# Logarithm, scan and exponentials tile by tile, and gamma's power in the rotary tables

## Chip, cores and metric

The kernel runs on the 8 cores of one Trainium2 chip. Each core takes one of eight prompts (2048 tokens) and 16 of 128 sample sequences (8 tokens each), with no exchange between cores. The metric is device time of the slowest core in microseconds.

## What is computed

A decoder layer: RMSNorm, one projection to eight blocks of 512 columns, two kinds of head with a state that is carried along the tokens, an output projection, and an MLP with squared ReLU. Cut to what the change touches:

```python
# retention heads: rotary q and k, scalar decay gamma_h = 1 - 2^(-5-h)
b = cumsum(log_g)                       # in a chunk
A = (q k^T) * exp(b_t - b_s), t >= s
o = A v + (q * exp(b)) S
S = S * exp(b_last) + (k * exp(b_last - b))^T v
o_r = o * rsqrt(mean(o*o) + 1e-6) * ret_norm_w * silu(rg)
# HGRN2 heads: f = lb + (1-lb) sigmoid(hf), k = 1 - f, log_g = log f per channel, same recurrence
```

## The kernel before

A core has 17 tiles of 128 tokens: 16 of the prompt, one with the samples. The mixer runs first, step by step; then six blocks of the output projection and MLP. The kernel writes the order of every engine's queue by hand, with semaphores between them; no planner moves anything.

In the mixer, step s (2 to 16) projects tile s and works off the recurrence of tile j = s - 2. TensorE's list for a step is eight units of the projection (`proj`) and, between them, the small products of tile j: `qk_transposes`, `kt_transposes`, `scores_ret`, `scores_hg`, `update_ret`, `out_ret`, `update_hg`, `h_transposes` (of tile s + 2), `sums_ret`, `out_hg`, `sums_hg`. Four of the column blocks are projected channel by token, two tiles at a time: an even step computes the forget gates (block 5) and HGRN queries (4) of tiles s and s + 1, an odd step the two output gates (3, 7) of s - 1 and s. The last four units are query, key and value of retention (0, 1, 2) and HGRN's value (6), in every step for tile s alone. Units write three PSUM banks in turn, so the first unit of a step waits until VectorE has read the retention key (the sixth unit) of the step before, and the third one until ScalarE has copied `vph` (the eighth).

ScalarE has two function tables: the step's SiLU and tanh come first, then a table load, and then squares, logarithms and exponentials. For the forget gates of tile i, `log_f` takes the logarithm (line 1585), VectorE `scan`s it (line 1271), `exp_f` takes the end factors (1594) and two exponentials (1595, 1597), and VectorE makes `kt_qt` from them (ktP, line 1280, and qtP, 1285). An even step does this for tile s, and also the logarithm, scan and exponentials of tile s + 1, the latter at its end. An odd step thus only has `kt_qt` to do. Between these stand the root of the retention's sums (`rstd_ret`: 1623 logarithm, 1625 exponential), which releases `sums_hg`, and the square of x for a later tile (`square_x`, 1539).

Rotary: VectorE multiplies the projection in PSUM by cosine and sine (lines 1251 and 1252, for query and for key), and GpSimd takes difference and sum of halves (619, 620). The power of gamma isn't in the query: keys' side carries gamma^-(t+1) in `values_ret`, the queries are left without gamma^(t+1), and as the norm of the output removes a factor, only epsilon must be scaled. This is done by a product of ones with a table `epsr` (line 851), added to the sums of squares. GpSimd also decays both states (636, 641), multiplies outputs with their norm (647, 653), and issues, at the end of steps 2 to 10, two DMAs each that stage w_up, w_out and w_down in bf16 in DRAM.

SyncE's queue holds the loads of x and of the cos/sin tables `cs` (two tiles a piece, two buffers): `load_x_mixer(i)` waits until tile i - 2 is normed, `load_cs(p)` until the key rotary of tile 2p - 3, an odd one, is done; the load of x for the odd tile 2p + 1 stands behind it.

Of the kernel before, what the change touches and what calls it, by code (L numbers as in the profile page):

```python
# [8 lines left out]
F32 = mybir.dt.float32  # L9
# [6 lines left out]
NT = 17  # L16
# [55 lines left out]
def build_nc():  # L72
# [22 lines left out]
    epsr_d = din("epsr", [2, 2, 512], BF16)  # L95
# [3 lines left out]
    gtab_d = din("gtab", [128, 2, 2, 4])  # L99
# [13 lines left out]
    with ExitStack() as ctx:  # L113
# [6 lines left out]
        gtab = A("gtab", [2, 2, 4], F32)  # L120
        masks = A("masks", [4, 128], BF16)
        nwT = A("nwT", [2], F32)
        epsr = A("epsr", [2, 512], BF16)
# [145 lines left out]
        d_gt = sem("d_gt")  # L269

# [105 lines left out]
        NCST = 4  # L376
# [47 lines left out]
        def _(sp):  # L424
# [28 lines left out]
            load_cs(0)  # L453
            for n in range(6, 10):
                load_win(n)
            load_x_mixer(2)
            load_consts(((gtab, gtab_d),), d_gt)
# [6 lines left out]
            sp.wait_ge(g_pad, 3)  # L464
            load_consts(((nwT, nwT_d), (masks, masks_d), (epsr[0:2], epsr_d), (rowm, rowm_d)), d_cst)
# [125 lines left out]
        def _(g):  # L591
# [11 lines left out]
            for tile in (epsr, ktz[0], ktz[1]):  # L603
                g.memset(tile, 0.0).then_inc(g_pad, 1)
# [9 lines left out]
            def rotated(i, first, second, dst):  # L614
                rv = rt[first], rt[second]
                x_cos = rv[0].rearrange("p (h two) d -> p h two d", two=2)
                x_sin = rv[1].rearrange("p (h two) d -> p h two d", two=2)
                dv = dst.rearrange("p h (two d) -> p h two d", two=2)
                g.tensor_tensor(out=dv[:, :, 0, :], in0=x_cos[:, :, 0, :], in1=x_sin[:, :, 1, :], op=ALU.subtract)  # L619
                return g.tensor_tensor(out=dv[:, :, 1, :], in0=x_sin[:, :, 0, :], in1=x_cos[:, :, 1, :], op=ALU.add)  # L620

# [33 lines left out]

            rotated_q(0)
            rotated_q(1)
            rotated_k(0)
            rotated_k(1)
            g.wait_ge(d_gt, 16)  # L660
# [3 lines left out]
            for s in range(2, 18):  # L664
                j = s - 2
                decayed_ret(j)
                decayed_hg(j, 0)
                if s < NT:
                    rotated_q(s)
                normed_ret(j)  # L670
                if s < NT:
                    rotated_k(s)
                decayed_hg(j, 1)
                normed_hg(j)
                stage(2 * j)
                stage(2 * j + 1)
# [49 lines left out]
        def _(pe):  # L726
# [118 lines left out]
            def sums_ret(j):  # L845


                pe.wait_ge(a_sqr, j + 1)
                pe.wait_ge(v_ktmh, 2 * j + 2)
                pe.matmul(ps[T1], lhsT=ones, rhs=sqr, start=True, stop=False)  # L850
                pe.matmul(ps[T1], lhsT=ones, rhs=epsr[:, 0 if j < 16 else 1, :],
                          start=False, stop=True).then_inc(p_ssr, 1)
# [135 lines left out]
            def sample_sums(s):  # L988

                pe.wait_ge(v_us, 8 * s + 8)  # L990
                pe.wait_ge(a_sqs, s + 1)
                sq = (sqr if s < 2 else sqh)[:, 0:256]
                mm = pe.matmul(ps[7][:, 0:256], lhsT=ones, rhs=sq, start=True, stop=s >= 2)
                if s < 2:
                    mm = pe.matmul(ps[7][:, 0:256], lhsT=ones, rhs=epsr[:, 1, 256 * s:256 * s + 256], start=False, stop=True)
                mm.then_inc(p_sss, 1)
# [156 lines left out]
        def _(v):  # L1153
# [88 lines left out]
            def rotary(i, cb):  # L1242
                bank = bank_of[i, cb]
                r0 = 0 if cb == 0 else 2
                v.wait_ge(p_cb[cb], i + 1)
                if i >= 1:
                    v.wait_ge(g_qrot if cb == 0 else g_ktm, i)
                v.wait_ge(d_cs[i // 2 % 2], 16 * (i // 4 + 1))
                tab = cs[i // 2 % 2]
                pv = ps[bank].rearrange("p (h d) -> p h d", h=8)  # L1250
                v.tensor_tensor(out=rt[r0], in0=pv, in1=bc_mid(tab[:, 0, i % 2, :], 8), op=ALU.mult)  # L1251
                v.tensor_tensor(out=rt[r0 + 1], in0=pv, in1=bc_mid(tab[:, 1, i % 2, :], 8),  # L1252
                                op=ALU.mult).then_inc(v_rotq if cb == 0 else v_rotk, 1)
# [72 lines left out]
            v.wait_ge(g_pad, 3)  # L1326
            for s in range(2, 17):
                j = s - 2
                first_half = s % 2 == 0
                copy_qkT(j)  # L1330
                if first_half:
                    decay(s)
                mask_ret(j)
                copy_ktz(j, 0)
                if first_half and s < 16:
                    decay(s + 1)
                mask_hg(j)
                state_ret(j)
                copy_ktz(j, 1)
                state_hg(j, 0)  # L1340
                if s == 2:
                    normed(4)
                gated_ret(j)
                if first_half:
                    scan(s)
                    rotary(s, 0)
                    kt_qt(s)
                    rotary(s, 1)
                    if s < 16:
                        scan(s + 1)  # L1350
                else:
                    kt_qt(s)
                    rotary(s, 0)
                    rotary(s, 1)
                state_hg(j, 1)
                values_ret(s)
                gated_hg(j)
                if s + 3 < NT:
                    normed(s + 3)
# [163 lines left out]
        def _(a):  # L1523
# [94 lines left out]
            def rstd_ret(j):  # L1618

                a.wait_ge(p_ssr, j + 1)  # L1620
                if j >= 1:
                    a.wait_ge(g_ogr, j)
                a.activation(out=rsr, in_=ps[T1 if j < 16 else 7], func=AF.Ln, scale=1.0 / 128).then_inc(a_lr, 1)
                a.wait_ge(a_lr, j + 1)
                a.activation(out=rsr, in_=rsr, func=AF.Exp, scale=-0.5).then_inc(a_rr, 1)
# [59 lines left out]
            for s in range(2, 17):  # L1685
# [40 lines left out]
                if s % 2 == 0 and s < 16:  # L1726
                    exp_f(s + 1)
# [20 lines left out]
            def rstd_sample(s):  # L1748

                a.wait_ge(p_sss, s + 1)  # L1750
                if s < 2:
                    a.activation(out=rsr[:, 0:256], in_=ps[7][:, 0:256], func=AF.Ln, scale=1.0 / 128.0).then_inc(a_ls, 1)
                else:
                    a.activation(out=rsr[:, 0:256], in_=ps[7][:, 0:256], func=AF.Ln, scale=1.0 / 128.0, bias=epst).then_inc(a_ls, 1)
# [108 lines left out]
def _consts():  # L1863
# [11 lines left out]
    gtab = np.zeros((128, 2, 2, 4), dtype=f32)  # L1875
    epsr = np.zeros((2, 2, 512), dtype=ml_dtypes.bfloat16)
    p = np.arange(128)
    for kind, j in ((0, p), (1, p % 8)):
        gtab[:, kind, 0, :] = np.exp(-(j[:, None] + 1) * lg[None, :]) * SCALE

        e = (128 * EPS * np.exp(-2 * (j[None, :] + 1) * lg[:, None])).reshape(512)
        epsr[0, kind] = e.astype(ml_dtypes.bfloat16)
        epsr[1, kind] = (e - epsr[0, kind].astype(np.float64)).astype(ml_dtypes.bfloat16)
# [10 lines left out]
    for j in range(16):  # L1894
# [7 lines left out]
        "epsr": epsr,  # L1902
# [52 lines left out]
```

## Time and profile before

| | us |
|---|---|
| median of 3 runs | 924.39 (923.36 to 925.64) |
| the profiled execution | 921.37 |
| its span, slowest core (6) | 919.8 |
| spans of the eight cores | 916.0 to 919.8 |
| TensorE busy in the span | 856.5 (93%) |
| ScalarE, VectorE, GpSimd busy | 444.0, 434.0, 295.9 |
| granted TensorE clock | 0.990 to 0.995 |

The span is from the first to the last instruction. Busy shares are means over stages: start (to about 72 us), mixer loop (to about 355 us), and blocks of the MLP, so the timeline must be read by stage. An idle time in brackets behind a row is that of the engine just before the instruction, with what ended it.

### The profile page before, as it was taken

To read this page: it belongs to the slowest core of one execution; us is meant where nothing else is said; L and a number is where in the kernel's file an instruction comes from. 1 tells how busy PE (TensorE), PEld (TensorE's weight loads), DVE (VectorE), ACT (ScalarE), POOL (GpSimd) and SP (SyncE) were. 2 spreads that over 40 slices of the span, in tenths; PEclk is the share of its full clock that TensorE was granted. 3 is DMA by queue.
4 is the path that set the end of the run, shared out by engine and by line. 5 is a ranking of instruction groups with operands and counts; after the bars stand their busy time and mean duration, and the time that the engine had idled before them with its cause. 6 is when DMAs were issued, how large, how long until landed. Compare 5 with 4: busy or idle time off the path is not lost.

```text
span 919.8 us, 18142 instructions; the slowest of 8 cores (916.0 to 919.8 us)
## 1 busy us (share of the span) xinstructions
PE 856.5 (93%) x5907; PEld 520.2 (57%) x5986; DVE 434.0 (47%) x657; ACT 444.0 (48%) x818; POOL 295.9 (32%) x313
## 2 busy tenths in 40 slices
PE   2569999999998999799999999999999999999997
PEld 2336776667666774664456545654465445644763
DVE  3655776776677767421245132532266215721512
ACT  4656877878787765531236222641254115411421
POOL 2202655565445544331015300540045103610220
PEclk9979999999999999999999999999999999999999
DMA  8990699999997019666657984699459965894793
GB/s 254 330 311 24 71 139 122 133 140 116 144 120 113 2 45 314 216 224 230 234 183 235 313 276 183 227 288 310 183 162 322 286 239 183 263 309 151 245 305 148
DMA packets 36990, 186.04 MB, mean 202 GB/s; under 512 B 4514, under 2 KB 6818, under 8 KB 22436
## 3 DMA queue, kind: packets, MB, share of 16 engines
q1 hardware_dynamic: 32020, 166.01, 55.8%
q0 software_dynamic: 4880, 18.88, 17.8%
q8 instruction: 51, 0.84, 0.4%
q14 instruction: 39, 0.32, 0.1%
HBM read 185.92 MB, written 36.70 MB: 242 GB/s over the span
## 4 chain that ended last, share of the span: by engine, by line
PE 74%; DMA 11%; ACT 5%; issue 4%; DVE 3%; POOL 1%; SPq 0%; DVEq 0%; ACTq 0%; POOLq 0%
PE ps L1045 25%; PE ps L1093 22%; PE ps L746 8%; DMA xt<-x 7%; PE ps L941 5%; PE ps L756 4%; DMA wf<-w_in 4%; PE ps L1067 2%; PE ps L960 1%; ACT win L1552 1%; PE ps L916 1%; POOL Sr L636 1%; PE ps L752 1%; PE ps L1012 1%; DVE rt L1251 1%
## 5 line engine op out<-in xcount | busy, mean ns | idle before, releaser
L1045 PE MATMUL ps<-h2T,wring 128*128 128x384 bf16 (+1 forms) x1488 | 233.7, 317 | 0.8
L1093 PE MATMUL ps<-wring,aT 128*128 128x512 bf16 x935 | 210.4, 379 | 1.3
L717 POOL TENSOR_TENSOR aT<-rl 128x384 bf16<-128x384 f32 (+1 forms) x96 | 83.2, 867 | 363.6 <-ACT rl L1788 363.2
L1045 PEld LDWEIGHTS ps<-h2T,wring 128*128 128x128 bf16 x1488 | 144.2, 98 | 81.5
L1788 ACT ACTIVATE rl<-ps 128x384 f32<-128x384 f32 (+1 forms) x192 | 89.4, 472 | 143.3 <-PE ps L1045 138.5
L1093 PEld LDWEIGHTS ps<-wring,aT 128*128 128x128 bf16 x960 | 93.5, 98 | 110.2
L756 PE MATMUL ps<-win,ogT 128*128 128x512 bf16 x525 | 125.1, 383 | 20.9 <-ACT win L1552 13.6
L746 PE MATMUL ps<-ogT,win 128*128 128x256 bf16 x1024 | 126.6, 280 | 9.6 <-ACT vph L1604 3.0
L746 PEld LDWEIGHTS ps<-ogT,win 128*128 128x128 bf16 x1024 | 99.9, 100 | 29.1 <-issue 13.9
L1420 DVE TENSOR_TENSOR aT<-rl 128x384 bf16<-128x384 f32 (+1 forms) x96 | 61.3, 641 | 111.9 <-ACT rl L1788 111.0
L756 PEld LDWEIGHTS ps<-win,ogT 128*128 128x128 bf16 x544 | 51.3, 98 | 68.4 <-issue 17.5
L1397 DVE TENSOR_TENSOR Xb<-Xb,ps 128x512 f32<-128x512 f32 x34 | 21.8, 683 | 104.5 <-PE ps L941 104.5
L1770 ACT ACTIVATE h<-Xb 128x1024 bf16<-128x1024 f32 x17 | 17.9, 1056 | 99.0 <-DVE Xb L1397 99.0
L1429 DVE TENSOR_TENSOR Xb<-Xb,ps 128x512 f32<-128x512 f32 x32 | 20.6, 684 | 92.8 <-PE ps L1093 70.5
L1779 ACT ACTIVATE h2T<-ps 128x1024 bf16<-128x1024 bf16 x17 | 17.4, 1022 | 74.7 <-PE ps L960 74.7
L941 PE MATMUL ps<-wout,ogT 128*128 128x512 bf16 x223 | 50.6, 379 | 0.1
L619 POOL TENSOR_TENSOR qrot<-rt,rt 128x256 bf16<-128x256 f32 x17 | 14.1, 829 | 89.8 <-DVE rt L1252 89.8
L636 POOL TENSOR_TENSOR Sr<-Sr,gtab 128x512 f32<-128x512 f32 x16 | 16.6, 1039 | 81.4 <-DVE Sr L1215 81.4
L641 POOL TENSOR_TENSOR Sh<-Sh,lastP 128x512 f32<-128x512 f32 x32 | 33.5, 1045 | 18.6 <-DVE Sh L1223 18.6
L1407 DVE SCALAR_TENSOR_TENSOR h<-Xb,ss,nffn 128x1024 bf16<-128x1024 f32 x17 | 22.2, 1306 | 33.0 <-ACT ss L1531 33.0
L941 PEld LDWEIGHTS ps<-wout,ogT 128*128 128x128 bf16 x224 | 21.7, 98 | 25.3
L1223 DVE TENSOR_TENSOR Sh<-Sh,ps 128x512 f32<-128x512 f32 x32 | 21.7, 678 | 14.9 <-PE ps L832 14.9
(176 smaller groups left out, 1144.2 us busy)
## 6 DMA issues: line engine op xcount, KB each, us to landing
wring<-wu_s SPq DMA_DIRECT2D x48, 1024.0 KB, 6.0
wring<-wd_s SPq DMA_DIRECT2D x48, 1024.0 KB, 10.7
wf<-w_in SPq DMA_DIRECT2D x16, 1024.0 KB, 12.3
xt<-x SPq DMA_DIRECT2D x17, 512.0 KB, 19.6
Xb<-x SPq DMA_DIRECT2D x17, 512.0 KB, 11.1
wu_s<-w_up POOLq DMA_DIRECT2D x8, 1024.0 KB, 25.9
wd_s<-w_down POOLq DMA_DIRECT2D x8, 1024.0 KB, 50.0
y<-Xb SPq DMA_DIRECT2D x16, 512.0 KB, 11.2
```

The lines of the kernel that those rows point to most:

```text
L636: g.tensor_tensor(out=Sr, in0=Sr, in1=bc_last(gtab[:, 0, 1, :], 128), op=ALU.mult).then_inc(g_Sr, 1)
L641: g.tensor_tensor(out=Sh, in0=Sh, in1=last.broadcast_to([128, 4, 128]), op=ALU.mult).then_inc(g_Sh, 1)
L717: g.tensor_tensor(out=aT[:, f, 0:n], in0=rl[m % 4][:, 0:n], in1=rl[m % 4][:, 0:n], op=ALU.mult).then_inc(g_aT, 1)
L746: mm = pe.matmul(ps[bank][:, 256 * k:256 * k + 256].rearrange("p (i t) -> p i t", i=2), lhsT=win[n][:, kc, h * 128:(h + 1) * 128], rhs=hT[ ...
L756: mm = pe.matmul(ps[bank], lhsT=hT[:, i, kc, :], rhs=win[n][:, kc, :], start=kc == 0, stop=kc == 7)
L941: mm = pe.matmul(ps[bank], lhsT=ogT[:, i, mc, :], rhs=wout[:, mc, half * 512:(half + 1) * 512], start=mc == 0, stop=mc == 7)
L1045: mm = pe.matmul(ps[bank][:, 0:n], lhsT=wup[w % NR][:, kc, (f % 4) * 128:(f % 4 + 1) * 128], rhs=h2T[:, kc, 0:n], start=kc == 0, stop=kc == 7)
L1093: mm = pe.matmul(ps[2 * l + half], lhsT=aT[:, 4 * q + f, l * 128:(l + 1) * 128], rhs=wdn[w % NR][:, f, half * 512:(half + 1) * 512], start ...
L1397: op = v.tensor_tensor(out=xh, in0=xh, in1=ps[OP_BANKS[l][half] if b == 0 else 6 + half], op=ALU.add)
L1407: v.scalar_tensor_tensor(out=h2[t % 2], in0=Xb[b % 2][:, l, :], scalar=ss2[:, t % 2, :], in1=nffn, op0=ALU.mult, op1=ALU.mult).then_inc(v_ ...
L1420: v.tensor_tensor(out=aT[:, f, 0:n], in0=rl[m % 4][:, 0:n], in1=rl[m % 4][:, 0:n], op=ALU.mult).then_inc(v_aT, 1)
L1788: a.activation(out=rl[m % 4][:, 0:n], in_=ps[up_bank(b, f)][:, 0:n], func=AF.Relu).then_inc(a_rl, 1)
```

## The change

Each mixer step takes logarithm, scan and exponentials of its own tile, in odd and even steps alike (`log_f(s)`, `exp_f(s)`, `scan(s)`), and VectorE's order in odd steps becomes that of even ones. The decay (line 1262) of both tiles stays in even steps. Queries get gamma^(t+1): GpSimd multiplies the cos/sin table of a tile by the power of gamma per head (`decayed_cs`, a product of 128x512 f32 into `qtab`), at the end of the step before, ahead of the staging DMAs, and the query rotary reads `qtab` in place of `cs`. The epsilon product and its table go; the logarithm gets epsilon as a bias. At the start, the gamma table is loaded ahead of three weight pieces, a memset goes, and the constants no longer wait for the memsets.

```diff
@@ SyncE
             load_cs(0)
+            load_consts(((gtab, gtab_d),), d_gt)
             for n in range(6, 10):
                 load_win(n)
             load_x_mixer(2)
-            load_consts(((gtab, gtab_d),), d_gt)
...
-            sp.wait_ge(g_pad, 3)
-            load_consts(((nwT, nwT_d), (masks, masks_d), (epsr[0:2], epsr_d), (rowm, rowm_d)), d_cst)
+            load_consts(((nwT, nwT_d), (masks, masks_d), (rowm, rowm_d)), d_cst)
@@ GpSimd
+            def decayed_cs(i):
+
+                if i == 0:
+                    g.wait_ge(d_gt, 16)
+                g.wait_ge(d_cs[i // 2 % 2], 16 * (i // 4 + 1))
+                if i >= 1:
+                    g.wait_ge(v_rotq, i)
+                tab = cs[i // 2 % 2][:, :, i % 2, :].unsqueeze(2).broadcast_to([128, 2, 4, 64])
+                pw = gtab[:, 0 if i < 16 else 1, 2, :].unsqueeze(1).unsqueeze(3).broadcast_to([128, 2, 4, 64])
+                g.tensor_tensor(out=qtab, in0=tab, in1=pw, op=ALU.mult).then_inc(g_qtab, 1)
...
+            decayed_cs(0)
             rotated_q(0)
+            decayed_cs(1)
             rotated_q(1)
             rotated_k(0)
             rotated_k(1)
-            g.wait_ge(d_gt, 16)
+            decayed_cs(2)
...
                 normed_hg(j)
+                if s + 1 < NT:
+                    decayed_cs(s + 1)
                 stage(2 * j)
@@ TensorE
-                pe.matmul(ps[T1], lhsT=ones, rhs=sqr, start=True, stop=False)
-                pe.matmul(ps[T1], lhsT=ones, rhs=epsr[:, 0 if j < 16 else 1, :],
-                          start=False, stop=True).then_inc(p_ssr, 1)
+                pe.matmul(ps[T1], lhsT=ones, rhs=sqr, start=True, stop=True).then_inc(p_ssr, 1)
@@ VectorE, rotary
+                if cb == 0:
+
+                    v.wait_ge(g_qtab, i + 1)
+                    pv = ps[bank].rearrange("p (h two d) -> p h two d", h=4, two=2)
+                    for k in range(2):
+                        op = v.tensor_tensor(out=rt[k].rearrange("p (h two) d -> p h two d", two=2), in0=pv,
+                                             in1=qtab[:, k].unsqueeze(2).broadcast_to([128, 4, 2, 64]), op=ALU.mult)
+                    op.then_inc(v_rotq, 1)
+                    return
@@ VectorE, step
                 gated_ret(j)
-                if first_half:
-                    scan(s)
-                    rotary(s, 0)
-                    kt_qt(s)
-                    rotary(s, 1)
-                    if s < 16:
-                        scan(s + 1)
-                else:
-                    kt_qt(s)
-                    rotary(s, 0)
-                    rotary(s, 1)
+                scan(s)
+                rotary(s, 0)
+                kt_qt(s)
+                rotary(s, 1)
                 state_hg(j, 1)
@@ ScalarE, step
                 cast_ret(j)
-                if s % 2 == 0:
-                    log_f(s)
+                log_f(s)
                 cast_hg(j, 0)
-                if s % 2 == 0 and s < 16:
-                    log_f(s + 1)
                 if 2 < s < NT - 2:
                     copy_hT(s + 2)
-                if s % 2 == 0:
-                    exp_f(s)
+                exp_f(s)
                 square_hg(j)
                 rstd_ret(j)
...
                 rstd_hg(j)
-                if s % 2 == 0 and s < 16:
-                    exp_f(s + 1)
```

## Rows read from the trace of the kernel before

**Rows 1.** The page: mean busy share of the DMA engines in 40 slices; loads of x.

```profile
DMA  8990699999997019666657984699459965894793
...
xt<-x SPq DMA_DIRECT2D x17, 512.0 KB, 19.6
```

**Rows 2.** Timeline, TensorE, steps 5 and 6: start us, duration, engine, line, instruction.

```profile
129.69 1.91 PE L746 MATMUL ps<-ogT,win 128*128 128x256 bf16 x16
...
147.81 1.91 PE L746 MATMUL ps<-ogT,win 128*128 128x256 bf16 x16
...
152.19 1.91 PE L746 MATMUL ps<-ogT,win 128*128 128x256 bf16 x16
...
164.62 1.89 PE L756 MATMUL ps<-win,ogT 128*128 128x512 bf16 x8 [0.91 <-ACT rsr L1623]
...
166.63 1.91 PE L746 MATMUL ps<-ogT,win 128*128 128x256 bf16 x16
```

**Rows 3.** Timeline, ScalarE, step 6.

```profile
156.45 0.60 ACT L1566 ACTIVATE B<-ps 128x512 f32<-128x512 f32 x1 [1.60 <-PE ps L746]
...
159.37 0.62 ACT L1585 ACTIVATE B<-B 128x512 f32<-128x512 f32 x1
...
161.83 0.21 ACT L1594 ACTIVATE lastP<-B 128x8 f32<-128x8 f32 x1
```

**Rows 4.** Timeline, VectorE, step 6.

```profile
160.23 1.23 DVE L1271 TENSOR_TENSOR_SCAN B<-scanm,B 128x512 f32<-128x512 f32 x1 [0.27 <-ACT B L1585]
...
163.46 0.69 DVE L1280 SCALAR_TENSOR_TENSOR ktP<-B,B 128x512 bf16<-128x512 f32 x1 [0.83 <-ACT B L1597]
164.07 1.22 DVE L1285 SCALAR_TENSOR_TENSOR qtP<-B,B 128x512 bf16<-128x512 f32 x1
...
165.81 0.68 DVE L1252 TENSOR_TENSOR rt<-ps,cs 128x512 f32<-128x512 f32 x1
```

**Rows 5.** Timeline, GpSimd, step 6.

```profile
162.84 0.73 POOL L619 TENSOR_TENSOR qrot<-rt,rt 128x256 bf16<-128x256 f32 x1 [3.75 <-DVE rt L1252]
163.53 1.22 POOL L620 TENSOR_TENSOR qrot<-rt,rt 128x256 bf16<-128x256 f32 x1
```

**Rows 6.** Timeline, VectorE, step 5: the end of the key rotary.

```profile
145.19 0.68 DVE L1252 TENSOR_TENSOR rt<-ps,cs 128x512 f32<-128x512 f32 x1
```

**Rows 7.** Timeline, SyncE's DMA queue, end of step 5.

```profile
146.36 2.80 SPq L432 DMA_DIRECT2D xt<-x  x2
```

**Rows 8.** Timeline, ScalarE, ends of steps 4 and 8.

```profile
129.17 1.06 ACT L1539 ACTIVATE hbf<-xt 128x1024 bf16<-128x1024 f32 x1 [1.14 <-DMA xt<-x]
...
204.22 1.06 ACT L1539 ACTIVATE hbf<-xt 128x1024 bf16<-128x1024 f32 x1 [2.30 <-DMA xt<-x]
...
207.30 0.20 ACT L1594 ACTIVATE lastP<-B 128x8 f32<-128x8 f32 x1
...
208.65 0.58 ACT L1604 ACTIVATE vph<-ps 128x512 bf16<-128x512 f32 x1
```

**Rows 9.** Timeline, TensorE: step 9 begins, its third unit, step 10 begins.

```profile
203.58 1.91 PE L746 MATMUL ps<-ogT,win 128*128 128x256 bf16 x16
...
209.37 1.91 PE L746 MATMUL ps<-ogT,win 128*128 128x256 bf16 x16 [0.81 <-ACT vph L1604]
...
222.66 1.91 PE L746 MATMUL ps<-ogT,win 128*128 128x256 bf16 x16
```

**Rows 10.** Timeline, TensorE: steps 15 and 16 begin.

```profile
318.06 1.91 PE L746 MATMUL ps<-ogT,win 128*128 128x256 bf16 x16
...
335.41 1.95 PE L752 MATMUL ps<-ogT,win 128*128 128x128 bf16 x32
```

**Rows 11.** Timeline, VectorE and GpSimd: decays of gates in steps 4 and 6, of a state.

```profile
114.67 0.87 DVE L1262 TENSOR_SCALAR B<-B,homl,lbh 128x256 f32<-128x256 f32 x2 [0.58 <-ACT B L1560]
...
138.26 1.04 POOL L636 TENSOR_TENSOR Sr<-Sr,gtab 128x512 f32<-128x512 f32 x1 [2.60 <-DVE Sr L1215]
...
151.61 0.74 DVE L1262 TENSOR_SCALAR B<-B,homl,lbh 128x256 f32<-128x256 f32 x2 [0.58 <-ACT B L1560]
```

More of the change, by code:

```diff
@@ L94, in build_nc @@
     nwT_d = din("nwT", [128, 2])
-    epsr_d = din("epsr", [2, 2, 512], BF16)
     lbl_d = din("lbl", [128, 2, 4])
@@ L98, in build_nc @@
     cs_d = din("cs", [9, 128, 2, 2, 64])
-    gtab_d = din("gtab", [128, 2, 2, 4])
+    gtab_d = din("gtab", [128, 2, 3, 4])
     masks_d = din("masks", [128, 4, 128], BF16)
@@ L119, in build_nc @@
         ident = A("ident", [128], BF16)
-        gtab = A("gtab", [2, 2, 4], F32)
+        gtab = A("gtab", [2, 3, 4], F32)
         masks = A("masks", [4, 128], BF16)
         nwT = A("nwT", [2], F32)
-        epsr = A("epsr", [2, 512], BF16)
+        qtab = A("qtab", [2, 4, 64], F32)
         ones = A("ones", [128], BF16)
@@ L269, in build_nc @@
         d_gt = sem("d_gt")
+        g_qtab = sem("g_qtab")
         a_ss1 = sem("a_ss1")
@@ L374, in build_nc @@
         v_y = sem("v_y")
-        NCST = 4
+        NCST = 3
         FREE = {5: a_tanh, 4: a_silq, 3: a_gate, 7: a_gateh, 0: v_rotq, 1: v_rotk, 2: v_vp, 6: a_vph}
@@ L602, in _ @@
             g.memset(scanm[:, 1, :].rearrange("p (n t) -> p n t", t=8)[:, :, 0:1], 0.0).then_inc(g_scanm, 1)
-            for tile in (epsr, ktz[0], ktz[1]):
+            for tile in ktz:
                 g.memset(tile, 0.0).then_inc(g_pad, 1)
@@ L992, in sample_sums @@
                 sq = (sqr if s < 2 else sqh)[:, 0:256]
[L993 to L996, printed above, removed]
+                pe.matmul(ps[7][:, 0:256], lhsT=ones, rhs=sq, start=True, stop=True).then_inc(p_sss, 1)
             def up_begin(f, c0, c1):
@@ L1252, in rotary @@
                 v.tensor_tensor(out=rt[r0 + 1], in0=pv, in1=bc_mid(tab[:, 1, i % 2, :], 8),
-                                op=ALU.mult).then_inc(v_rotq if cb == 0 else v_rotk, 1)
+                                op=ALU.mult).then_inc(v_rotk, 1)
             def decay(i):
@@ L1325, in _ @@
             v.wait_ge(d_cst, 16 * NCST)
-            v.wait_ge(g_pad, 3)
+            v.wait_ge(g_pad, 2)
             for s in range(2, 17):
@@ L1622, in rstd_ret @@
                     a.wait_ge(g_ogr, j)
-                a.activation(out=rsr, in_=ps[T1 if j < 16 else 7], func=AF.Ln, scale=1.0 / 128).then_inc(a_lr, 1)
+                a.activation(out=rsr, in_=ps[T1 if j < 16 else 7], func=AF.Ln, scale=1.0 / 128, bias=epst[:, 0:1]).then_inc(a_lr, 1)
                 a.wait_ge(a_lr, j + 1)
@@ L1750, in rstd_sample @@
                 a.wait_ge(p_sss, s + 1)
[L1751 to L1754, printed above, removed]
+                a.activation(out=rsr[:, 0:256], in_=ps[7][:, 0:256], func=AF.Ln, scale=1.0 / 128.0, bias=epst).then_inc(a_ls, 1)
                 a.wait_ge(a_ls, s + 1)
@@ L1874, in _consts @@
     lg = np.log(gam)
-    gtab = np.zeros((128, 2, 2, 4), dtype=f32)
-    epsr = np.zeros((2, 2, 512), dtype=ml_dtypes.bfloat16)
+    gtab = np.zeros((128, 2, 3, 4), dtype=f32)
     p = np.arange(128)
@@ L1879, in _consts @@
         gtab[:, kind, 0, :] = np.exp(-(j[:, None] + 1) * lg[None, :]) * SCALE
-        e = (128 * EPS * np.exp(-2 * (j[None, :] + 1) * lg[:, None])).reshape(512)
-        epsr[0, kind] = e.astype(ml_dtypes.bfloat16)
-        epsr[1, kind] = (e - epsr[0, kind].astype(np.float64)).astype(ml_dtypes.bfloat16)
+        gtab[:, kind, 2, :] = np.exp((j[:, None] + 1) * lg[None, :])
     gtab[:, 0, 1, :] = np.exp(128 * lg)[None, :]
@@ L1901, in _consts @@
         "gtab": gtab,
-        "epsr": epsr,
         "masks": masks.astype(bf),
```

## Prediction, before the change was built

> **What bounds the kernel now.** I read the slices of the page first: TensorE is busy nearly everywhere, so the time is TensorE's work plus its waits, and from about 70 to 300 us the DMA engines are full as well [rows 1]. The change lies in the mixer loop (steps s = 2 to 16, 72 to 355 us), so I read TensorE's timeline there. A step begins with its first unit of the projection (16 matmuls of 256 columns, or 8 of 512; eight units to a step). Step 5 runs from 129.69 to 147.81 = 18.12 us, step 6 to 166.63 = 18.82 us [rows 2]. Even steps wait 0.91 us for the logarithm of the retention's sums (line 1623) ahead of their last unit [rows 2], because ScalarE then has two logarithms (the first at 159.37), the end factors (161.83) and two exponentials in front of it [rows 3]. Odd steps have none of these in that place; their 18.12 us are matmuls plus 0.45 us of short waits at the head. Without waits a step would be 17.67 us.
>
> What else ends an even step is easier to miss. The next step's first unit takes the PSUM bank that the key rotary (line 1252, second instance) reads. That ends at 165.81 + 0.68 = 166.49 and the unit starts 0.14 later [rows 2, 4]. So an even step is closed by this chain: fourth unit done, last SiLU at 156.45, table load, square, logarithm 159.37, scan 160.23, query rotary, exponentials, ktP 163.46, qtP 164.07, key rotary, next step 166.63: 10.18 us from the SiLU, whose start is 8.64 us into the step [rows 2 to 4]. TensorE's own work closes odd steps instead.
>
> The third view is the DMA queue of SyncE. Loads of x for odd tiles stand behind a load of cos/sin tables that waits for the odd step's key rotary. In step 5 this rotary ends at 145.87, and x goes out at 146.36 [rows 6, 7]. The load lands after some 20 us (median 19.6 [rows 1]), since staging of weights fills the engines, and ScalarE's square of x then waits for it near the even step's end [rows 8]. In step 9 even TensorE waits for it: the square starts at 204.22, the third unit at 209.37 with 0.81 us of idle [rows 8, 9].
>
> **The change, part by part.**
>
> Even steps lose one logarithm ahead of the scan's readers and, at their end, one scan and one set of three exponentials. The logarithm occupies 0.52 us of ScalarE, but the end factors at 161.83 need the scan, which ends 160.23 + 1.23 = 161.46 [rows 3, 4]: at most 0.3 us come free. And what follows doesn't take even these. ktP and qtP have two operands in SBUF. GpSimd's first query product runs from 162.84 to 163.57, ktP from 163.46, the second product stretches from 0.73 to 1.22 us and qtP to 1.22 [rows 4, 5]: four instructions one at a time, so that qtP ends 2.45 us after GpSimd's start, however early ktP's operand is ready within the first product. That start hangs on the query rotary, which follows the scan, which doesn't move. The Trainium skill (GPSIMD Engine Reference, Specifications) says that the two engines share their SBUF interfaces and collide when VectorE has two SBUF inputs or a 2-port mode; the trace agrees, with the 1.22 us. So an even step stays at 18.82 us (bounds 18.53, if the 0.3 comes free, and 18.82).
>
> Odd steps get logarithm, scan and exponentials ahead of kt and qt. Their ScalarE reaches its last SiLU at the same point of the step, as TensorE's order is the same there, and then everything is as in an even step: they become 8.64 + 10.18 = 18.82 us, against 18.12. What hid their lighter chain is gone. The short waits at their head (0.45 us) go too, since the even step's last scan (about 1.2 us of VectorE) no longer stands ahead of the copies. That doesn't help beyond the 18.82, which is counted from a head without waits (the third unit 152.19 - 147.81 = 4.38 us into the step [rows 2]). Price: +0.70 us each for steps 3 to 13, six of them, = +4.2. Step 15, which has no transposes of x, is now 335.41 - 318.06 = 17.35 [rows 10] and its chain is as long as the others': +1.47.
>
> The load of x. The key rotary of an odd step ends 1.94 us ahead of the next step now (145.87 against 147.81) and 0.14 ahead of it then, as in even steps (166.49 against 166.63). So x leaves 1.80 us later, and its 20 us of landing aren't shortened, because the queue stays full. Back come 1.35 us, the exponentials of the next tile between 207.30 and 208.65 that no longer stand between the square and the copy of vph, for which the third unit waits [rows 8]. In step 9: x at 0.64 us into the step (204.22 - 203.58) becomes 2.44, the unit starts 5.15 - 1.35 = 3.80 us later, at 6.24 instead of 4.38: a wait of 1.86 us, a step of 20.68 against 222.66 - 203.58 = 19.08, +1.60 [rows 8, 9]. That is 0.90 us beyond the 0.70 already counted. Steps 11 and 13 are of this kind too: +2.7 for three. Step 5: x at -0.52 becomes 1.28, the unit 5.08, a wait of 0.70; step 7 alike: +1.4 together.
>
> The epsilon product goes: one matmul of 512 columns per tile, at most 0.24 us (eight such make 1.89 us in the unit at 164.62 [rows 2]). In the loop it lies ahead of the wait for the logarithm, so the wait grows by as much: nothing. Behind the loop, where TensorE does bound, go two halves and the last prompt tile's: -0.2 in all, bounds -0.5 and 0. The bias of the logarithm costs nothing that the rows could show.
>
> GpSimd's table product, 128x512 f32, stands in no row. Its nearest is the decay of the retention state, same shape and engine, 1.04 us [rows 11]; bounds 0.73 (one query product) and 2.44 (two held up) [rows 5]. I take 1.04. It comes at the end of a step ahead of the staging DMAs; GpSimd idles 2.60 us before that state decay [rows 11], which covers it and, in the main, the upper bound too; and the query rotary wants it only behind the next scan. So nothing on this path. But in even steps it may meet VectorE's decays (line 1262), a pair of which took 0.74 us in step 6 and 0.87 in step 4 [rows 11]. Behind the pair from 151.61 the mask of 0.7 us is over at 153.05, and the scores that need it follow the third unit, 152.19 + 1.91 = 154.10 less some overlap [rows 2, 11]: about 0.9 us of room. If the pair waits for the end of one product and for the whole new one, 0.36 + 1.04 = 1.40, then 0.5 us pass to TensorE. Bounds 0 to +0.5 in each of seven even steps, +3.5; I take 0, as step 4's pair lost only 0.13. By the skill's rule above, a decay in a 2-port mode would be held by the product, and the sum would lie nearer to the upper bound.
>
> At the start, the gamma table moves ahead of weight loads on SyncE, and the pads' wait was long met. The second query rotary can be late by one table product, 1.04 us; but up to 60 us the DMA engines are full with w_in, for whose pieces the casts wait [rows 1], which hides it. The gamma load itself is 8 KB. Nothing; bounds 0 to +1.
>
> Sum: +4.2 + 1.47 + 2.7 + 1.4 - 0.2 = +9.6 us. The profiled execution (921.37 us, its span 919.8 and 1.6 around it) would become 931.0; the median, 3.0 above that execution, 924.39 + 9.6 = 934.0.
>
> **Rivals.**
>
> Faster: the halves balance. This holds if the key rotary doesn't close the step and x isn't late. Then the wait for line 1623 closes every step: 0.91 less the 0.3 that come free and plus the 0.2 of the missing matmul, over 17.67 - 0.2 us of matmuls, is 18.28. Six even steps gain 0.54, steps 3 to 7 lose 0.16, steps 9 to 13 gain 0.8 (from 19.08), step 15 loses 0.1: -3.2 + 0.5 - 2.4 + 0.1 = -5.0, 919.4. It decides if the chain behind the SiLU falls from 10.18 to 9.64 us. For it speaks that even steps carry some 2 us more of ScalarE; against it, that the scan is no earlier and that qtP's collision stands in every even step. Chance 0.12.
>
> No change: the odd steps' new work fits in slack and the even steps keep their waits, time 924 within 2.8. Against it: step 5's key rotary is done 1.94 us ahead of the next step, and the chain to come ends it 2.5 us later than that allows for (18.68 us into the step, against 16.18). Chance 0.08.
>
> Slower, but x isn't late: if the loads land in less than 20 us once shifted, +9.6 - 4.1 = +5.5, 929.9. Chance 0.20. Slower still: the table product holds the decays, +9.6 + 3.5, 937.5. Chance 0.15. The forecast itself 0.45.
>
> **How the numbers follow.** The likeliest is 934.0. The unknown costs give 937.5 upward, 938.5 with the start, some 939. Downward, 929.9 less 2.3 (0.29 in all but the x-bound steps) is 927.6; I go on to 925 to take in part of what lies between that and no change. About 0.3%, 2.8 us, can be told from no change here. Faster 0.12, same 0.10 (with the lowest of the slower cases), slower 0.78.
>
> **What would show it.** Right: even and odd steps of equal length, about 18.8, in the early loop; in odd steps qtP at 1.22 us and a wait for line 1623; x issued at or after the start of the even step; ScalarE's waits for x at 4 us and more, and TensorE's waits for vph in steps 5 to 13. Wrong: odd steps near 18.1, or steps near 18.3 with no wait for the rotary's bank; x landing much sooner than after 20 us; decays of over 1 us.

## The result, and the profile after

| | before | after |
|---|---|---|
| median, us | 924.39 (921.62 to 925.64) | 930.03 (927.67 to 931.46) |
| ratio, 95% interval | | 1.0065 [1.0034, 1.0095] |
| the profiled execution, us | 921.37 | 931.46 |
| spans of the eight cores | 916.0 to 919.8 | 925.6 to 929.9 |

The changed kernel is slower by 0.65%, some 6 us. In some comparisons a few executions were in a slow state, with one die or both at a lower granted clock: medians here are of all executions, while the ranges in brackets, the ratios and their intervals leave the slow ones out, so that a ratio is not the quotient of two medians (without them the two medians are 923.88 and 929.87). A second comparison (after_again, below) gave 929.21 against 920.49, 1.0097 [1.0080, 1.0114]. The two intervals share 1.0080 to 1.0095; 934.0 was forecast for the median and 931.0 for the profiled execution.

The page of the changed kernel, with the DMA slices and the loads of x that answer to [rows 1]:

```profile
span 929.9 us, 18232 instructions; the slowest of 8 cores (925.6 to 929.9 us)
...
DMA  8990699999996008667656994699559965894793
...
xt<-x SPq DMA_DIRECT2D x17, 512.0 KB, 19.4
```

The engines are as full as before over the loop, and the loads of x land after 19.4 us by the median (19.6 before). TensorE's timeline (core 6, the slowest of before; it answers to [rows 2]), steps 5, 6 and 7, with the product of ones that waits for the root, the first unit of each step, and in step 7 the scores of retention (line 807):

```profile
130.90 1.91 PE L760 MATMUL ps<-ogT,win 128*128 128x256 bf16 x16 [0.22 <-DVE rt L1270]
...
147.36 0.38 PE L869 MATMUL ps<-sqh,ones 128*128 128x512 bf16 x1 [0.78 <-ACT rsr L1634]
...
149.68 1.91 PE L760 MATMUL ps<-ogT,win 128*128 128x256 bf16 x16 [0.22 <-DVE rt L1270]
...
166.14 0.38 PE L869 MATMUL ps<-sqh,ones 128*128 128x512 bf16 x1 [0.78 <-ACT rsr L1634]
...
168.46 1.91 PE L760 MATMUL ps<-ogT,win 128*128 128x256 bf16 x16 [0.22 <-DVE rt L1270]
...
173.40 0.38 PE L807 MATMUL ps<-qkT 128*128 128x128 bf16 x4 [0.62 <-DVE qkT L1191]
...
188.02 1.91 PE L760 MATMUL ps<-ogT,win 128*128 128x256 bf16 x16 [0.22 <-DVE rt L1270]
```

Steps 5 and 6 are both 18.78 us long, end with the same 0.78 us of waiting for line 1634 (1623 before), and hand over to a unit that waits for the key rotary (line 1270, 1252 before). The odd step got the even step's close. Step 7 is 19.56 us long, and the 0.8 us more are late x: the scores wait for VectorE's copy of query and key, which stands behind the norm of that x.

VectorE of the odd step 7 (core 6), which answers to [rows 4], and GpSimd of the same step [rows 5]:

```profile
181.66 1.22 DVE L1289 TENSOR_TENSOR_SCAN B<-scanm,B 128x512 f32<-128x512 f32 x1 [0.27 <-ACT B L1596]
...
184.67 0.88 DVE L1298 SCALAR_TENSOR_TENSOR ktP<-B,B 128x512 bf16<-128x512 f32 x1 [0.60 <-ACT B L1608]
185.46 1.21 DVE L1303 SCALAR_TENSOR_TENSOR qtP<-B,B 128x512 bf16<-128x512 f32 x1
...
187.20 0.67 DVE L1270 TENSOR_TENSOR rt<-ps,cs 128x512 f32<-128x512 f32 x1
```

```profile
184.27 0.72 POOL L618 TENSOR_TENSOR qrot<-rt,rt 128x256 bf16<-128x256 f32 x1 [3.75 <-DVE rt L1262]
184.96 1.17 POOL L619 TENSOR_TENSOR qrot<-rt,rt 128x256 bf16<-128x256 f32 x1
```

The chain of even steps now runs in an odd one: scan, query rotary, GpSimd's two products with ktP and qtP one after the other, key rotary done at 187.87, next step 0.15 later.

The load of x on core 0, the slowest: SyncE's queue, ScalarE and TensorE in steps 12 and 13 (they answer to [rows 7, 8, 9]).

```profile
266.44 3.08 SPq L432 DMA_DIRECT2D xt<-x  x2
```

```profile
288.43 1.06 ACT L1550 ACTIVATE hbf<-xt 128x1024 bf16<-128x1024 f32 x1 [5.30 <-DMA xt<-x]
```

```profile
266.09 1.91 PE L760 MATMUL ps<-ogT,win 128*128 128x256 bf16 x16 [0.22 <-DVE rt L1270]
...
284.87 1.91 PE L760 MATMUL ps<-ogT,win 128*128 128x256 bf16 x16 [0.23 <-DVE rt L1270]
...
291.03 0.38 PE L799 MATMUL ps<-ident,ktP 128*128 128x128 bf16 x4 [2.06 <-ACT rsh L1642]
```

x goes out 0.35 us after step 12 begins, as forecast, and lands 22.0 us later; ScalarE stands still for 5.30 us. TensorE waits 2.06 us at the transposes of kt, and another 0.62 at the scores behind them.

For the whole loop I read the step lengths from the timelines of all eight cores and took means, so that one core's luck is out. Steps are counted here from the transposes of the query, some 1.75 us behind a step's first unit, so the start holds 1.75 us of step 2, and "the rest" begins 1.75 us into step 16:

| mean of 8 cores, us | start to step 2 | steps 3, 5, 7, 9, 11, 13, 15 | even steps 4 to 14 (median) | steps 3 to 15 | the rest |
|---|---|---|---|---|---|
| before | 73.2 | 18.12, 18.21, 18.37, 18.83, 18.95, 18.88, 17.38 | 18.83 | 241.7 | 582.7 |
| after | 74.2 | 18.73, 18.79, 19.52, 19.88, 20.13, 21.00, 18.82 | 18.78 | 249.6 | 582.9 |
| after_again | 72.2 | 18.73, 18.78, 19.48, 19.93, 20.43, 19.79, 18.82 | 18.78 | 248.7 | 582.7 |

The loss is in the loop, +7.9 us (+7.0 in after_again), and all in its odd steps. The start varies between executions by more than a change could be read from (71.9 to 74.2 us over all kernels here).

### The profile page after: what moved, and what is told of

It reads as the page before. It is cut to its first block, busy times and chain, and to the rows that moved or that the text cites. A ratio compares the mean times of both kernels' runs of the same rounds, so it can differ in the third digit from the quotient of the medians.

```text
span 929.9 us, 18232 instructions; the slowest of 8 cores (925.6 to 929.9 us)
## 1 busy us (share of the span) xinstructions
PE 862.0 (93%) x5968; PEld 517.5 (56%) x5968; DVE 449.6 (48%) x657; ACT 446.7 (48%) x818; POOL 311.1 (33%) x329
## 3 DMA queue, kind: packets, MB, share of 16 engines
q0 software_dynamic: 4880, 18.88, 17.6%
## 4 chain that ended last, share of the span: by engine, by line
PE 67%; DMA 13%; ACT 6%; issue 6%; DVE 6%; POOL 1%; DVEq 1%; SPq 0%; ACTq 0%; POOLq 0%
PE ps L1054 25%; PE ps L1102 22%; DMA xt<-x 9%; PE ps L760 6%; PE ps L953 5%; DMA wf<-w_in 4%; PE ps L1076 2%; DVE B L1289 1%; POOL Sr L646 1%; DVE rt L1269 1%; ACT win L1563 1%; PE ps L928 1%; ACT B L1608 1%; PE ps L997 1%; PE ps L972 1%
## 5 line engine op out<-in xcount | busy, mean ns | idle before, releaser
L770 PE MATMUL ps<-win,ogT 128*128 128x512 bf16 x544 | 130.1, 385 | 14.7 <-ACT win L1563 14.7
L1781 ACT ACTIVATE h2T<-ps 128x1024 bf16<-128x1024 bf16 x17 | 17.4, 1022 | 74.7 <-PE ps L972 74.7
L651 POOL TENSOR_TENSOR Sh<-Sh,lastP 128x512 f32<-128x512 f32 x32 | 33.5, 1048 | 18.5 <-DVE Sh L1232 18.5
L646 POOL TENSOR_TENSOR Sr<-Sr,gtab 128x512 f32<-128x512 f32 x16 | 16.6, 1039 | 47.1 <-DVE Sr L1224 47.1
L630 POOL TENSOR_TENSOR qtab<-cs,gtab 128x512 f32<-128x512 f32 x17 | 17.9, 1055 | 40.8 <-DMA gtab<-gtab 25.9
## 6 DMA issues: line engine op xcount, KB each, us to landing
xt<-x SPq DMA_DIRECT2D x17, 512.0 KB, 19.4
```

What stands on the lines that cost most here:

```text
L646: g.tensor_tensor(out=Sr, in0=Sr, in1=bc_last(gtab[:, 0, 1, :], 128), op=ALU.mult).then_inc(g_Sr, 1)
L651: g.tensor_tensor(out=Sh, in0=Sh, in1=last.broadcast_to([128, 4, 128]), op=ALU.mult).then_inc(g_Sh, 1)
L770: mm = pe.matmul(ps[bank], lhsT=hT[:, i, kc, :], rhs=win[n][:, kc, :], start=kc == 0, stop=kc == 7)
```

## The experiments

Step lengths below are again means of eight cores, those of odd steps without step 15 where a range is given, and differences are taken before rounding. Times are compared with runs of the kernel before on the same chip.

**e1_split: the order alone, on the kernel before.** Tile by tile, without gamma's tables and with the epsilon product.

```diff
-                if first_half:
-                    scan(s)
-                    rotary(s, 0)
-                    kt_qt(s)
-                    rotary(s, 1)
-                    if s < 16:
-                        scan(s + 1)
-                else:
-                    kt_qt(s)
-                    rotary(s, 0)
-                    rotary(s, 1)
+                scan(s)
+                rotary(s, 0)
+                kt_qt(s)
+                rotary(s, 1)
...
-                if s % 2 == 0:
-                    log_f(s)
+                log_f(s)
...
-                if s % 2 == 0:
-                    exp_f(s)
+                exp_f(s)
```

> The kernel before with the tile-by-tile order of logarithm, scan and exponentials alone; gamma, epsilon product and tables stay. Theory (the order costs, the rest is neutral): steps of 18.8 us in both parities with the wait for the key rotary and, since the epsilon product stays, a wait for line 1623 that is 0.2 us shorter than in the changed kernel; 5 to 6 us slower than before, as the whole change. Rival (GpSimd's table product and the start cost a part): 3 us or less slower.

926.35 against 919.60 us, 1.0078 [1.0061, 1.0095]. Even steps 18.79, odd ones 18.73, 18.78, 19.38, 19.36, 19.77, 19.71, 18.83; loop 247.3. The order alone loses most of what the whole change loses: 6.8 us by the medians where 5 to 6 were expected, and 5.6 in the loop against 7.9 and 7.0. TensorE of e1_split, core 6:

```profile
127.95 1.91 PE L746 MATMUL ps<-ogT,win 128*128 128x256 bf16 x16 [0.31 <-DVE rt L1252]
...
144.32 0.38 PE L857 MATMUL ps<-sqh,ones 128*128 128x512 bf16 x1 [0.47 <-ACT rsr L1616]
...
146.73 1.91 PE L746 MATMUL ps<-ogT,win 128*128 128x256 bf16 x16 [0.31 <-DVE rt L1252]
```

The wait for the root is 0.47 here and 0.78 in the changed kernel: the epsilon matmul ahead of it, at 0.2 us, makes up most of the difference. The step is the same 18.78 us, since the key rotary closes it.

**e2_gamma: gamma's tables alone.** The changed kernel with before's order for logarithm, scan and exponentials (the diff of e1_split backwards, on the changed kernel).

> The changed kernel with the old order of logarithm, scan and exponentials: gamma's power, the product on GpSimd and the missing epsilon product alone. Theory: odd steps are closed by TensorE and lose the 0.21 us of the product, 7 x 0.21 = 1.5 us; even ones stay; some 1 us is lost at the start: 0 to 1.5 us faster. Rival (the table product holds VectorE's decays and the start is later): 1 to 3 us slower.

919.28 against 919.60 us, 1.0006 [0.9993, 1.0019]: nothing measurable. But two things cancel in it. Odd steps 3 and 5 fell from 18.12 and 18.21 to 17.91, even ones rose from 18.83 to 19.0. Timelines of e2_gamma, core 6, step 6, of VectorE and of GpSimd, which answer to [rows 11]:

```profile
150.13 1.74 DVE L1280 TENSOR_SCALAR B<-B,homl,lbh 128x256 f32<-128x256 f32 x2 [0.67 <-ACT B L1578]
```

```profile
150.20 1.04 POOL L630 TENSOR_TENSOR qtab<-cs,gtab 128x512 f32<-128x512 f32 x1
```

The missing epsilon matmul gives its 0.2 us where TensorE itself closes the step. The table product meets the decays, a pair of which takes 1.74 us instead of 0.74, and 0.2 us of that is passed on to an even step.

**e3_xfirst and e5_before_xfirst: x ahead of cos/sin.** In both orders, SyncE loads x of an odd tile without waiting behind the table.

```diff
                 load_x_mixer(i)
-                if i % 2 == 0:
+                if i % 2 == 1 and i >= 7:
                     load_cs(i // 2)
+            load_cs(8)
```

> The changed kernel, with the load of the cos/sin table issued behind the load of x for the odd tile, so that x no longer waits for the key rotary. Theory: TensorE's extra waits of steps 5 to 13 go, about 1 us each in four or five steps on core 6 and up to 4 us on the slowest core: 4 to 6 us faster than the changed kernel, within 2 us of before. Steps stay at 18.8 us. Rival (x is late because the DMA engines are full, whenever it is issued): within 1.5 us of the changed kernel.

> The kernel before with the load of x for odd tiles ahead of the cos/sin load, so what the late x costs before the change. Theory: steps 9, 11 and 13 lose their waits for vph, 1 to 3 us faster than before on the slowest core; together with the same edit on the changed kernel, this tells how much of the loss is x. Rival (x isn't on the path before): within 0.5 us.

On the changed kernel: 923.56 against 919.60, 1.0047 [1.0032, 1.0062]. On before: 918.55 against 919.94, 0.9981 [0.9967, 0.9995]. The steps are now regular: before 18.12 and 18.83 (loop 239.1), changed 18.78 in both parities (loop 245.4), and ScalarE waits for x nowhere in the loop. One stretch of the changed one is odd. In step 10, on every core, TensorE stops within the fourth unit for 0.45 to 1.82 us and waits for nothing that the profile shows; core 6:

```profile
227.62 1.47 PE L761 MATMUL ps<-ogT,win 128*128 128x256 bf16 x12
...
230.37 0.60 PE L761 MATMUL ps<-ogT,win 128*128 128x256 bf16 x4 [1.27 <-issue]
```

Without this stop, 1.3 us on the mean core, the loop is 244.2. Leaving it out is a choice, and the steps bear it out: six odd steps of 18.78 for 18.12, step 15, and six even ones that are 0.05 shorter make 5 us as well. So the order costs 5.0 us (244.2 against 239.1) with x out of the way (5.7 forecast). Late x costs 5.5 in the changed kernel (249.6 against 244.2) where it cost 2.6 before (241.7 against 239.1): +2.9, and +2.0 by after_again (4.1 forecast).

**e4_rotk: the key rotary off the close.** VectorE reads the key from PSUM ahead of ktP and qtP.

```diff
                 rotary(s, 0)
-                kt_qt(s)
                 rotary(s, 1)
+                kt_qt(s)
```

> The changed kernel with VectorE's key rotary ahead of kt and qt. Theory (the key rotary closes the step behind qtP's collision, and holds the load of x): the rotary ends about 2.4 us earlier in a step; the wait for its bank (0.23) goes and only line 1634's 0.78 stays: steps of 18.55, 13 x 0.23 = 3 us, and x is issued 2.4 us earlier, which takes another 2 to 5: 5 to 7 us faster than the changed kernel. Rival (ScalarE's chain alone sets the step): no more than 1.5 us faster.

918.13 against 919.60 us, 0.9989 [0.9979, 0.9998]. Even steps 18.70, odd ones 18.3 to 18.5. TensorE of e4_rotk, core 6, step 5 and the heads around it:

```profile
127.20 1.91 PE L760 MATMUL ps<-ogT,win 128*128 128x256 bf16 x16
...
140.99 1.89 PE L770 MATMUL ps<-win,ogT 128*128 128x512 bf16 x8
...
143.66 0.38 PE L869 MATMUL ps<-sqh,ones 128*128 128x512 bf16 x1 [0.78 <-ACT rsr L1634]
...
145.60 1.91 PE L760 MATMUL ps<-ogT,win 128*128 128x256 bf16 x16
```

Moving one instruction takes back the whole loss. The first unit no longer waits, so the rotary did close the steps, and next behind it is the root of the retention's sums. x goes out earlier again as well: ScalarE's waits for it on this core are 0.26 to 1.62 us, where they were 2.96 to 3.52. The loop is 241.1, 8.5 under the changed kernel. The loop without late x was 244.2, so the closing itself accounts for some 3 us of that, and the larger part is x in time.

**e6_qrot_late: the collision of the close moved.** GpSimd's query products go behind a product of the output, so that ktP and qtP have the SBUF to themselves.

```diff
+                normed_ret(j)
                 if s < NT:
                     rotated_q(s)
-                normed_ret(j)
```

> The changed kernel with GpSimd's query rotation behind the norm of the retention output, which waits for line 1636; so it no longer meets kt and qt. Theory (the collision lengthens the chain): qtP at 0.69 us in every step, the key rotary ends at least 0.5 us earlier in the step, the 0.23 us wait for its bank goes, x leaves earlier; steps of 18.55, 3 to 5 us faster than the changed kernel. Rival (the collision is paid elsewhere, as GpSimd is now late for its other work): within 1 us of the changed kernel or slower.

928.02 against 919.94 us, 1.0078 [1.0049, 1.0107]. Odd steps fall (18.29, 18.41, 18.54, 18.71, 18.94, 18.82, 18.44), even ones rise to 19.76. VectorE, GpSimd and TensorE of e6_qrot_late, core 6, step 6:

```profile
151.24 2.53 DVE L1280 TENSOR_SCALAR B<-B,homl,lbh 128x256 f32<-128x256 f32 x2 [0.99 <-ACT B L1571]
153.69 0.68 DVE L1209 TENSOR_TENSOR ATm<-ps,masks 128x512 bf16<-128x512 f32 x1
...
163.82 0.69 DVE L1298 SCALAR_TENSOR_TENSOR ktP<-B,B 128x512 bf16<-128x512 f32 x1 [0.61 <-ACT B L1608]
164.43 0.69 DVE L1303 SCALAR_TENSOR_TENSOR qtP<-B,B 128x512 bf16<-128x512 f32 x1
```

```profile
151.30 1.27 POOL L663 TENSOR_TENSOR ogT<-t1h,rsh 128x512 bf16<-128x512 f32 x1
152.54 1.08 POOL L630 TENSOR_TENSOR qtab<-cs,gtab 128x512 f32<-128x512 f32 x1
```

```profile
154.51 0.38 PE L815 MATMUL ps<-qtP,ktP 128*128 128x128 bf16 x4 [1.19 <-DVE ATm L1209]
```

qtP takes 0.69 us where it took 1.21. The steps without decays and without late x (3, 5 and 15) become 0.4 shorter: the collision was worth that in the close. But GpSimd's tail is shifted against VectorE's head, and now one pair of decays stands from 151.24 to 153.77, under two products in a row. The mask behind it is late by 1.19 us for TensorE. So the expected 3 to 5 us of gain didn't come, and the rival, that the collision is paid elsewhere, held.

**e7_open and e8_open_xfirst: both closers open.** VectorE reads all of PSUM (key rotary, state, values) before ktP and qtP; ScalarE takes the root before the exponentials; TensorE waits for kt and qt of both tiles of a pair before it first reads one.

```diff
@@ VectorE
                 rotary(s, 0)
-                kt_qt(s)
                 rotary(s, 1)
...
                 values_ret(s)
+                kt_qt(s)
@@ ScalarE
-                exp_f(s)
-                square_hg(j)
                 rstd_ret(j)
+                square_hg(j)
+                exp_f(s)
@@ TensorE
-                pe.wait_ge(v_ktT, j + 1)
+                pe.wait_ge(v_ktT, j // 2 * 2 + 2 if j < 16 else NT)
```

> The changed kernel with both closings taken off: on ScalarE the root of the retention's sums and the square of the HGRN output ahead of the exponentials, on VectorE kt and qt behind key rotary, state and values (TensorE waits for both tiles of a pair where it first reads them, two steps later). Theory (the logarithm of line 1634 and the key rotary close a step, TensorE closes it without them): steps of 17.5 to 17.7 us, 13 x 1.2 = 15 us faster than the changed kernel, 8 to 10 faster than before, less what late x then costs. Rival (another wait takes their place at once, the first candidates being vph and x): steps of 18.3 and more, no better than the run with the key rotary first.

> As the run before it, with x also ahead of the cos/sin load. Theory (once TensorE closes the steps, the 20 us landing of x is the next wait): 1 to 4 us faster than without. Rival: the same within 1 us, as the early key rotary already issues x in time.

e7_open: 914.14 against 919.94 us, 0.9930 [0.9903, 0.9957]; odd steps 18.1 to 18.5, even ones 18.5, loop 237.5. The expected steps of 17.5 to 17.7 us were not reached. e8, with x ahead of cos/sin: 915.19, 0.9934 [0.9907, 0.9961], loop 237.3, no different, so that late x costs nothing more once the rotary is early. TensorE of e7_open, core 6:

```profile
144.27 1.91 PE L760 MATMUL ps<-ogT,win 128*128 128x256 bf16 x16
...
149.04 0.38 PE L807 MATMUL ps<-qkT 128*128 128x128 bf16 x4 [0.44 <-DVE qkT L1191]
...
162.72 1.91 PE L760 MATMUL ps<-ogT,win 128*128 128x256 bf16 x16
```

The root's wait has gone, and the wait that is left stands at the head: VectorE's copy of query and key is late, behind its own tail of the step before.

**e9_normed, e10_nogamma, e11_nogamma_normed.** e9 is e7 with the norm of a later tile moved from VectorE's tail to behind that copy. e10 is e7's order without gamma's tables and with the epsilon product; e11 is e10 with e9's move.

```diff
                 copy_qkT(j)
+                if 3 <= s and s + 2 < NT:
+                    normed(s + 2)
...
-                if s + 3 < NT:
-                    normed(s + 3)
```

> The changed kernel once more, on the chip of the runs beside it, as their reference: 1.005 to 1.008 of before, steps of 18.8.

> The opened kernel, with the norm of x moved from VectorE's tail of a step behind the next step's copy of qkT, which waited for it. Theory (the 0.45 us wait for qkT is VectorE's tail and lies on the path): odd steps of 17.7 to 17.8, even ones 18.0 to 18.2, 4 to 6 us faster than the opened kernel, 11 faster than before. Rival (x leaves SyncE a little later and takes it back, or the decays of even steps, held by GpSimd's table product, do): no more than 1.5 us faster.

> The kernel before with the tile-by-tile order and both closings off, but without gamma's power in the tables, so with the epsilon product and without GpSimd's table product. Theory (TensorE closes the steps, so its product now costs 0.2 us each and GpSimd's product costs 0.3 us in even steps by the held decays): 15 x 0.21 = 3 us lost against 7 x 0.3 = 2 gained, within 1.5 us of the opened kernel. Rival (the table product costs nothing): 3 us slower than it. Rival (it costs more than shown): 2 us or more faster.

> As the run before it, with the norm of x behind the copy of qkT too. Theory: 2 to 5 us faster than without, and within 2 us of the opened kernel with the norm moved; whichever is lower is the version to keep.

| against 920.49 us | us | ratio | odd steps 3 to 13 | even steps | loop |
|---|---|---|---|---|---|
| e9_normed | 910.16, 910.37 | two runs, no interval | 17.5 to 18.0 | 18.46 | 234.2 |
| e10_nogamma | 912.47 | 0.9920 [0.9901, 0.9939] | 18.2 | 18.2 | 235.9 |
| e11_nogamma_normed | 910.64 | 0.9896 [0.9881, 0.9911] | 17.7 to 18.7 | 17.8 | 232.6 |

e11 beats both kernels: 9.9 us under before, some 18 under the changed one on the same chip. Its order is the change's, tile by tile, with the closers open and the norm moved, and without gamma's tables. TensorE of e11, core 6:

```profile
125.85 1.91 PE L746 MATMUL ps<-ogT,win 128*128 128x256 bf16 x16
...
143.52 1.91 PE L746 MATMUL ps<-ogT,win 128*128 128x256 bf16 x16
...
161.31 1.91 PE L746 MATMUL ps<-ogT,win 128*128 128x256 bf16 x16
```

Steps of 17.67 and 17.79 us: the 17.67 of matmuls that the prediction counted for a step without waits. Late x is back in some odd ones (step 9 takes 18.7). Between e10 and e7 lies the price of gamma's tables, even steps of 18.2 against 18.5, and between e11 and e9, where no wait for the copy hides any of it, 17.8 against 18.46. There TensorE waits for the mask behind the held decays, and without them nowhere at this place; e9, core 6, step 6:

```profile
150.01 0.38 PE L815 MATMUL ps<-qtP,ktP 128*128 128x128 bf16 x4 [0.69 <-DVE ATm L1209]
```

The groups by line and shape show the decays. In the loop on core 6, with mean ns as the second number behind the bar, first of the changed kernel, then of e11:

```profile
L1280 DVE TENSOR_SCALAR B<-B,homl,lbh 128x256 f32<-128x256 f32 x24 | 13.6, 604 | 1.1 <-ACT B L1571 1.0
```

```profile
L1262 DVE TENSOR_SCALAR B<-B,homl,lbh 128x256 f32<-128x256 f32 x24 | 9.0, 415 | 4.0 <-ACT B L1553 4.0
```

What wasn't tried is before with the same opening of the closers. So how much of e11's gain needs the tile-by-tile order, and how much is the openings' own, stays open.

## Why the prediction was right, and where it was not

**What closes a step: right.** Even steps are closed by SiLU, scan, GpSimd's products, qtP and the key rotary, and odd ones take this on: 18.78 us in both parities (18.82 forecast), with the rows that were named for it, qtP at 1.21 us and a wait for the root in odd steps. e4_rotk shows that it is this chain: with one instruction moved, the wait at the head is gone. e6_qrot_late shows the collision's share of it, 0.4 us. Steps 3 and 15 came out at 18.73 and 18.82 (18.82 each).

**+4.2 and +1.47 for the order: right in place, 0.6 too large.** With x out of the way it is 5.0 (e3 against e5). Even steps became 0.05 shorter each, which the prediction put at 0 with a bound of 0.29.

**x leaves 1.80 us later: right. Its price of +4.1: mis-sized, +2.9 or +2.0.** The step that failed is "its 20 us of landing aren't shortened, because the queue stays full". For the first of these loads they were shorter: issued at 112.46 on core 6 of the changed kernel, it was there when ScalarE came for it at 129.06, so in at most 16.6 us. That holds on six of the eight cores; on the other two it took 17.4 and 18.2. Before, it took 18.96 to 20.65 us on the four cores where ScalarE waited for it (19.80 on core 6), and at most 18.6 on the others.

```profile
129.06 1.04 ACT L1550 ACTIVATE hbf<-xt 128x1024 bf16<-128x1024 f32 x1
```

So step 5 took 18.79 instead of the 19.52 forecast. Step 7 met its 19.52. Steps 9, 11 and 13 would have been 18.83, 18.95 and 18.88 plus 0.70 and 0.90, so 20.43, 20.55 and 20.48, and were 19.88, 20.13 and 21.00: -0.55, -0.42 and +0.52. The loads that they wait for landed, by the mean of eight cores, after 20.60, 20.69 and 20.35 us before and after 20.06, 20.31 and 20.83 in the changed kernel: -0.54, -0.38 and +0.48. So in this execution the landing explains what was mis-sized. It varies by itself: single loads of odd tiles behind the first took from 18.8 us to 22.1, and step 13 was 19.79 in the other execution.

The prediction also named the wrong waiter. It costed the copy of vph and the third unit. Two others come first. ScalarE's root for HGRN (line 1642) stands right behind the square of x, and the transposes of kt, which take the bank that it reads, wait for it. And VectorE norms this x ahead of its copy of query and key, so the scores wait 0.62 us for that copy even where the transposes are in time (step 7 above). The size came out all the same, by luck: in step 9 on core 6 the third unit starts 3.84 us behind the square of x (208.35 to 212.19), and 3.80 was forecast.

Why the first load landed sooner is open; no run varied the traffic. The prediction took the DMA engines to be full from about 70 us on. The slices in [rows 1] are of 23 us each, and those from 69 to 115 us show 0 and 6 tenths, so the first load of an odd tile goes out soon after the engines have filled up.

**Epsilon product, -0.2 behind the loop: not seen.** The rest is 582.7 us before and 582.9 after. Where TensorE itself closes a step the matmul does give its 0.2 (odd steps of e2_gamma); in the changed kernel no step of the loop is of that kind.

**Table product: 0 in the changed kernel, as taken, but not for the reason given.** The prediction took 0 because a pair of decays had lost only 0.13 us before. Here it loses 0.80, so "decays of over 1 us", a sign of being wrong, came for the pair; what keeps the price at 0 is the room behind the decays, which the prediction had put at 0.9. VectorE of the changed kernel, core 6, step 6:

```profile
153.51 1.54 DVE L1280 TENSOR_SCALAR B<-B,homl,lbh 128x256 f32<-128x256 f32 x2 [0.19 <-ACT B L1571]
154.97 0.68 DVE L1209 TENSOR_TENSOR ATm<-ps,masks 128x512 bf16<-128x512 f32 x1
```

1.54 against 0.74 us in [rows 11], with the mask done at 155.65, 0.3 us before the third unit (154.07 + 1.91) ends. The product itself takes 1.06 us by the mean of 14 (1.04 taken). The Trainium skill (GPSIMD Engine Reference, Specifications) has the two engines contend for their SBUF interfaces also where VectorE is in a 2-port perf mode. No row shows the mode of the decay, which has one SBUF tensor, but the trace agrees in that it was held. Whether this costs anything hangs on the mask's room: nothing here, 0.2 us an even step in e2, 0.3 from e10 to e7, 0.7 from e11 to e9, and 1.0 in e6 (19.76 for 18.78). The rival that gave it 0.5 each, 937.5, fell for this kernel, but its mechanism is the one at work in those runs.

**The sum.** On the mean core: loop +7.9 (5.0 for the order, 2.9 for x) against +9.8. The profiled execution was 931.46 with 931.0 forecast, but this owes something to chance: a start 1.0 us longer, and a core whose last x took 22 us. The median was 930.03, as the offset of 3.0 us from the profiled execution to the median, which the prediction carried over, didn't recur. The forecast was 4.0 us too high, and the rival "slower, but x isn't late", 929.9, lies nearer by number than by mechanism: x is late.

**Faster rival (balance): its condition was the right one, its size not.** It wanted the key rotary off the close and x in time. e4_rotk gives this, but for some waits for x, and reaches 18.4 and 18.7, not 18.28 throughout. The wait for the root was well forecast: 0.91 - 0.3 + 0.2 = 0.81, and it is 0.78. But such a wait costs more than the row shows, since units otherwise overlap: the product that waits starts at 143.66, and without a wait would have started 1.73 us behind the unit at 140.99, so 0.94 us earlier. In even steps another 0.3 us come from the decays that the table product holds (a pair takes 1.46 us there). Step 15, for which this rival counted 0.1 us, went from 17.38 to 18.44.

## To carry to other kernels

Work that alternates between heavy and light steps should be evened out only after asking what closes each: if the light step is closed by the bottleneck engine and the heavy one by a chain of latencies, evening out gives the light step the chain and the heavy one nothing. Look for that closer at the first instruction of the next step: here it was a wait of 0.2 to 0.3 us, and not the longest one. Opening it and the one behind it (PSUM readers first, the rest behind) turned this order from 0.8% slower (e1) to 0.8% faster (e10), and 1.0% with the norm moved (e11). And an instruction at the end of the chain may gate a load that stands behind it in a queue: what it is late by, a load of 20 us under full DMA engines is late by too.

## What the runs showed of the hardware that was not expected

- A GpSimd product holds up a VectorE tensor_scalar of 256 f32 columns with a single SBUF operand: a pair took 0.74 us alone, 1.54 beside the last 0.3 us of one product and the whole of the next, 1.74 beside the last 0.1 us of one and the whole of the next (e2), and 2.53 beside two in a row (e6).
- The landing of 512 KB of x under full DMA engines isn't a constant: in the changed kernel at most 16.6 us on six cores for the load at some 112 us, and 18.8 to 22.1 later.
- A move that only shifts SyncE's loads (e3) put 0.45 to 1.82 us of waiting for nothing visible into the middle of one unit of TensorE, in the same step on all eight cores of the profiled execution. Its cause is open.
